# A depthwise convolution on TensorE: 8 shifts of 16 channels per stationary, even and odd tokens apart

## The diff under test

The input of the depthwise convolution is stored to DRAM with even and odd tokens apart. The 128 rows of a stationary are now 8 shifts (4 shifts of a token pair, 2 phases) of 16 channels, and its 32 columns are 16 channels times 2 phases of the output. Four steps of 8 tokens for each of 8 groups of channels make 32 matmuls of 256 columns for a chunk. The output then has the two phases on different partitions, so the sums of the LayerNorm are taken for each phase with its own stationary (8 matmuls of 256 columns for every chunk; before, 4 of 512 for two chunks). The result H is stored to DRAM (`tscr`) and loaded back with channels on partitions and the even tokens ahead of the odd ones; `proj_out` puts the tokens in order as it adds to X. Loads of `gscr` have 8 groups of 268 elements (1024 rows of 536 bytes for a chunk of 512 tokens) in place of 4 groups of 540 (512 rows of 1080 bytes). The eviction and the Silu are two instructions of half width each. Cut to its core:

```diff
-    gscr = nc.dram_tensor("gscr", [D, GW], BF16).ap()
+    gscr = nc.dram_tensor("gscr", [8, 2, 128, GW // 2], BF16).ap()
+    tscr = nc.dram_tensor("tscr", [5, 8, 65536], BF16).ap()
...
-        def proj_out(slabs_, t, l):
+        def proj_out(slabs_, t, l, split=False):
             n = TN[t]
             s_ = 1 if t == 4 else 0
             for oc in range(8):
@@ -993,7 +995,13 @@
                     return [(pb.ap[:, 0:n], wv[:, k, (oc % 4) * 128:(oc % 4 + 1) * 128], H[t][:, k, :], k == 0, k == 7,
                              sl.keys() + hc_(t, k), pb.keys()) for k in range(8)]
                 PE(f, sl.keys() + hk(t), pb.keys(), 8 * MMC * n / 512)
-                DVE("scalar_tensor_tensor", lambda oc=oc, pb=pb: (X[t][:, oc, :], pb.ap[:, 0:n], gate(l, 0, oc, s_), X[t][:, oc, :], ALU.mult, ALU.add),
+                def fx(oc=oc, pb=pb):
+                    xv, pv = X[t][:, oc, :], pb.ap[:, 0:n]
+                    if split:
+                        xv = xv.rearrange("q (n p) -> q p n", p=2)
+                        pv = pv.rearrange("q (p n) -> q p n", p=2)
+                    return (xv, pv, gate(l, 0, oc, s_), xv, ALU.mult, ALU.add)
+                DVE("scalar_tensor_tensor", fx,
                     pb.keys() + gkeys(l, 0) + [("X", t, oc)], [("X", t, oc)], c_dve(n, "stt"), bias=EVB)
...
         def conv_mixer(l, tiles):
             i2 = l // 2
             lay = Layout()
-            GRW = 540
+            GRW = 268
             NG = 3
             y_p = lay.pool("y", 8, 512, 7, True)
-            dwt_p = lay.pool("dwt", 1, 256)
-            c_p = lay.pool("c", 6, 256, 5, True)
-            grep_p = lay.pool("grep", NG, 2 * GRW)
+            c_p = lay.pool("c", 7, 256, 6, True)
+            grep_p = lay.pool("grep", NG, 4 * GRW)
             dgw_p = lay.pool("dgw", 8, 512)
-            dwt = buf(dwt_p, "dwt", "f")
-            DMA("sp", "dwt", lambda: [(dwt.ap[:, 0:256], dwT[:, i2 * 256:(i2 + 1) * 256])], [], dwt.keys(), 128 * 256 * 4)
+            dwt = buf(f_p, "dwt", "f")
+            DMA("sp", "dwt", lambda: [(dwt.ap[:, 0:512], dwT[:, i2 * 512:(i2 + 1) * 512])], [], dwt.keys(), 128 * 512 * 4)
             dg = [buf(dgw_p, "dgw", "bf") for _ in range(8)]
 
             def build_dg(c):
                 def f():
                     d4 = dwt.ap.rearrange("p (c x) -> p c x", c=8)
-                    return (dg[c].ap.rearrange("p (x m) -> p x m", m=32), IDB.unsqueeze(1).broadcast_to([128, 32, 32]),
-                            d4[:, c, :].unsqueeze(2).broadcast_to([128, 32, 32]), ALU.mult)
+                    return (dg[c].ap.rearrange("p (x m h) -> p x m h", m=16, h=2), IDB.unsqueeze(1).unsqueeze(3).broadcast_to([128, 32, 16, 2]),
+                            d4[:, c, :].rearrange("p (x h) -> p x h", h=2).unsqueeze(2).broadcast_to([128, 32, 16, 2]), ALU.mult)
                 DVE("tensor_tensor", f, CK + dwt.keys(), dg[c].keys(), 1.15)
 
...
-                    DVE("scalar_tensor_tensor", lambda sg=sg, pa=pa, g=g: (g.ap[:, 0:n], sg.ap[:, 0:n], 1.0, pa.ap[:, 0:n], ALU.add, ALU.mult),
+                    DVE("scalar_tensor_tensor", lambda sg=sg, pa=pa, g=g: (g.ap[:, 0:n].rearrange("q (p n) -> q n p", p=2), sg.ap[:, 0:n].rearrange("q (n p) -> q n p", p=2), 1.0,
+                                                                              pa.ap[:, 0:n].rearrange("q (n p) -> q n p", p=2), ALU.add, ALU.mult),
                         pa.keys() + sg.keys(), g.keys(), c_dve(n, "stt"), bias=EVB)
-                    DMA("sp", lambda g=g: "g%d" % g.slot, lambda c=c, g=g: [(gscr[c * 128:(c + 1) * 128, gcol(T0[t]):gcol(T0[t]) + n], g.ap[:, 0:n])],
+                    DMA("sp", lambda g=g: "g%d" % g.slot, lambda c=c, g=g: [(bass.AP(tensor=gscr.tensor, offset=c * 256 * (GW // 2) + gcol(T0[t]) // 2 - 1,
+                                                                                    ap=[[GW // 2, 128], [128 * (GW // 2) + 1, 2], [1, n // 2]]),
+                                                                            g.ap[:, 0:n].rearrange("q (p n) -> q p n", p=2))],
                         g.keys(), [("Gd", c, t)], 128 * n * 2)
+
+            before = {tiles[i + 1]: tiles[i] for i in range(len(tiles) - 1)}
...
             def chunk(t, c, pst, ys, yfs):
                 n = TN[t]
@@ -1353,45 +1365,47 @@
                     rd = [("Gd", c, 4)]
                 else:
                     rd = [("Gd", c, tj) for tj in range(max(0, t - 1), min(3, t + 1) + 1)]
-                w = n + 28
-                q0 = gcol(T0[t]) - HALF
+                nh = n // 2
+                w = nh + 12
 
                 def fl():
-                    gv = gr.ap.rearrange("p (j x) -> p j x", j=4)
-                    return [(gv[32 * s4:32 * s4 + 32, :, 0:w],
-                             gscr[c * 128:(c + 1) * 128, q0 + s4:q0 + s4 + w].rearrange("(j m) t -> m j t", j=4)) for s4 in range(4)]
-                DMA("sp", lambda: "gr%d" % gr.slot, fl, rd + [("gpad",)], gr.keys(), 128 * 4 * w * 2, cost=1.85, pieces=4)
+                    gv = gr.ap.rearrange("p (j x) -> p j x", j=8)
+                    e0 = (gcol(T0[t]) - HALF - 1) // 2
+                    return [(gv[32 * a:32 * a + 32, :, 0:w],
+                             gscr[c, :, :, e0 + a:e0 + a + w].rearrange("h (m j) t -> (h m) j t", j=8)) for a in range(4)]
+                DMA("sp", lambda: "gr%d" % gr.slot, fl, rd + [("gpad",)], gr.keys(), 128 * 8 * w * 2, cost=1.85, pieces=4)
                 py = ps("py", parts=1)
 
                 def f():
-                    gv = gr.ap.rearrange("p (j x) -> p j x", j=4)
-                    d4 = dg[c].ap.rearrange("p (j r m) -> p j r m", j=4, m=32)
+                    gv = gr.ap.rearrange("p (j x) -> p j x", j=8)
+                    d4 = dg[c].ap.rearrange("p (j r m) -> p j r m", j=8, m=32)
                     lst = []
-                    for r in range(8):
-                        for j in range(4):
-                            lst.append((py.ap[32 * j:32 * j + 32, 0:n], d4[:, j, r, :], gv[:, j, 4 * r:4 * r + n], r == 0, r == 7,
-                                        dg[c].keys() + gr.keys(), py.keys()))
+                    for x in range(2):
+                        for r in range(4):
+                            for j in range(4):
+                                lst.append((py.ap[32 * j:32 * j + 32, x * nh:(x + 1) * nh], d4[:, 4 * x + j, r, :], gv[:, 4 * x + j, 4 * r:4 * r + nh], r == 0, r == 3,
+                                            dg[c].keys() + gr.keys(), py.keys()))
                     return lst
-                y = buf(y_p, "y", "f")
-                PE(f, dg[c].keys() + gr.keys(), py.keys(), 8 * 0.216 * n / 512)
+                y = buf(y_p, "y", "f", parts=2)
+                PE(f, dg[c].keys() + gr.keys(), py.keys(), max(0.87 * n / 512, 0.8))
                 yf = buf(c_p, "ybf", "bf")
                 yq = buf(c_p, "ysq", "bf")
-                bd = vec("bdw", i2 * 8 + c, i2 * 8 + c + 1)
-                ACT("Identity", lambda: (y.ap[:, 0:n], py.ap[:, 0:n], {"bias": bd, "scale": 1.0}), py.keys() + VK, y.keys(), n, 1, bias=EVB)
+                for x in range(2):
+                    bd = vec("bdw", (i2 * 8 + c) * 2 + x, (i2 * 8 + c) * 2 + x + 1)
+                    ACT("Identity", lambda x=x, bd=bd: (y.ap[:, x * nh:(x + 1) * nh], py.ap[:, x * nh:(x + 1) * nh], {"bias": bd, "scale": 1.0}), py.keys() + VK, [y.k(x)], nh, 1, bias=EVB)
                 ACT("Square", lambda: (yq.ap[:, 0:n], y.ap[:, 0:n], {}), y.keys(), yq.keys(), n)
                 DVE("tensor_copy", lambda: (yf.ap[:, 0:n], y.ap[:, 0:n]), y.keys(), yf.keys(), c_dve(n, "2x"))
                 ys.append(y)
                 yfs.append((yf, yq))
-                if c % 2 == 1:
-                    (f0, q0_), (f1, q1_) = yfs[c - 1], yfs[c]
-
-                    def fst():
-                        return [(pst.ap[32 * i:32 * i + 32, 0:n], ONES[:, :], b_.ap[:, 0:n], c == 1, c == 7,
-                                 [("ones",)] + b_.keys(), [pst.k(i)]) for i, b_ in enumerate((f0, q0_, f1, q1_))]
-                    PE(fst, [("ones",)] + f0.keys() + q0_.keys() + f1.keys() + q1_.keys(), pst.keys(), 0.23 * n / 512)
+
+                def fst():
+                    return [(pst.ap[32 * i:32 * i + 32, 0:nh], EVOD[i % 2], b_.ap[:, x * nh:(x + 1) * nh], c == 0 and x == 0, c == 7 and x == 1,
+                             CK + b_.keys(), [pst.k(i)]) for x in range(2) for i, b_ in enumerate((yf, yf, yq, yq))]
+                PE(fst, CK + yf.keys() + yq.keys(), pst.keys(), 0.23 * n / 512)
 
             def ln(t, pst, ys):
-                n = TN[t]
+                nt = TN[t]
+                n = nt // 2
                 hi = buf(b_p, "hi", "bf")
...
                 for c in range(8):
                     y = ys[c]
-                    DVE("tensor_tensor", lambda y=y: (y.ap[:, 0:n], y.ap[:, 0:n], m.ap[:, 0:n], ALU.subtract), y.keys() + m.keys(), y.keys(), c_dve(n))
```

(77 more changed lines are left out.)

## The program it belongs to

```python
def conformer_conv(h, w_pw1, w_dw, b_dw, ln_g, ln_b, w_pw2):
    a = h @ w_pw1
    a1, a2 = jnp.split(a, 2, axis=-1)
    g = a1 * jax.nn.sigmoid(a2)
    y = conv(g, w_dw, padding=15, groups=D_MODEL) + b_dw     # width 31, one filter per channel
    mu, var = mean(y), mean(square(y - mu))                  # over the 1024 channels
    y = (y - mu) * rsqrt(var + eps) * ln_g + ln_b
    y = y * sigmoid(y)
    return y @ w_pw2

x = x + g1 * conformer_conv(modulated_rms_norm(x))
x = x + g2 * (square(relu(h2 @ w1)) @ w2)                    # h2: modulated_rms_norm(x)
```

## Where the time went without the edit

| | before |
|---|---|
| median time, us | 3064.43 |
| time of the profiled execution, us | 3063.49 |
| its span, us | 3061.9 |
| spans of the eight cores, us | 3048.6 to 3061.9 |
| PE / DVE / ACT busy | 96% / 61% / 39% |
| PE's share of the chain that ended last | 85% |
| DMA packets, MB | 139967, 213.39 |
| loads from gscr (SyncE's queue), median issue to landing, us | 3.5 |
| stores to gscr, median issue to landing, us | 1.8 |

### Profiler output for the unedited kernel

How to read it: one execution, slowest core, us unless ns; L and a number is a source line. 1 busy time by engine, 2 the same in 40 slices (tenths; PEclk the granted TensorE clock), 3 DMA queues, 4 the chain that set the end, 5 groups by cost and what they waited for, 6 DMA issues and landing times.

```text
span 3061.9 us, 42999 instructions; the slowest of 8 cores (3048.6 to 3061.9 us)
## 1 busy us (share of the span) xinstructions
PE 2931.8 (96%) x18239; PEld 1378.0 (45%) x18239; DVE 1881.7 (61%) x2941; ACT 1200.8 (39%) x1857; POOL 287.1 (9%) x545
## 2 busy tenths in 40 slices
PE   3889999999999989999999999999999999999998
PEld 1434455555454434555554433444444443444443
DVE  1555766666764467666668556765668346766667
ACT  3757611111465565111117567211117357411114
POOL 2001111111000101111100000011110010100000
PEclk9999999999999999999999999999999999999999
DMA  9507344433144753334422022254342473323102
GB/s 194 117 15 111 51 65 69 67 58 56 28 81 109 141 116 48 66 60 78 70 35 42 15 42 44 42 94 72 56 70 48 110 146 82 49 39 52 28 14 110
DMA packets 139967, 213.39 MB, mean 70 GB/s; under 512 B 18304, under 2 KB 66176, under 8 KB 139136
## 3 DMA queue, kind: packets, MB, share of 16 engines
q0 software_dynamic: 77904, 141.27, 29.4%
q1 hardware_dynamic: 61872, 69.38, 8.6%
HBM read 334.26 MB, written 17.56 MB: 115 GB/s over the span
## 4 chain that ended last, share of the span: by engine, by line
PE 85%; ACT 5%; DMA 5%; DVE 3%; SPq 1%; issue 0%; POOL 0%; DVEq 0%; ACTq 0%; POOLq 0%
PE ps L158 85%; ACT ARENA L158 3%; DVE ARENA L158 2%; DMA ARENA<-gscr 2%; ACT H L158 1%; DMA wr<-w_u 1%; DVE X L158 1%; DMA X<-xp 1%; DMA wr<-w_mod 1%; SPq L158 1%; DVE H L158 0%; ACT L158 0%; POOL wr L158 0%; DMA outp<-ARENA 0%; POOL CONSTB L158 0%
## 5 line engine op out<-in xcount | busy, mean ns | idle before, releaser
L158 PE MATMUL ps<-H,wr 128*128 128x512 bf16 (+1 forms) x7280 | 1539.8, 369 | 14.0 <-ACT ARENA L158 7.7
L158 ACT ACTIVATE ARENA<-ps 128x512 f32<-128x512 f32 (+4 forms) x939 | 586.1, 639 | 1516.0 <-PE ps L158 1506.9
L158 PEld LDWEIGHTS ps<-H,wr 128*128 128x128 bf16 x7280 | 702.5, 98 | 795.8 <-issue 29.8
L158 DVE SCALAR_TENSOR_TENSOR X<-ps,MODV,X 128x512 f32<-128x512 f32 (+1 forms) x1296 | 901.6, 719 | 160.0 <-PE ps L158 92.5
L158 PE MATMUL ps<-ARENA,wr 128*128 128x512 bf16 (+1 forms) x4608 | 962.3, 367 | 0.0
L158 DVE TENSOR_TENSOR ARENA<-ARENA 128x512 bf16<-128x512 f32 (+3 forms) x729 | 472.0, 661 | 572.0 <-ACT ARENA L158 571.9
L158 PEld LDWEIGHTS ps<-ARENA,wr 128*128 128x128 bf16 x4608 | 449.6, 98 | 495.2 <-issue 3.8
L158 PE MATMUL ps<-ARENA 128*32 128x512 bf16 (+3 forms) x3044 | 233.1, 360 | 37.7 <-DMA ARENA<-gscr 17.2
L158 POOL DMA_DIRECT2D wr<-w x256 | 135.7, 551 | 1240.9 <-PE ps L158 1240.5
L158 ACT ACTIVATE H<-ARENA,AB 128x512 bf16<-128x512 f32 (+1 forms) x296 | 192.8, 692 | 51.3 <-DVE ARENA L158 50.6
L158 DVE SCALAR_TENSOR_TENSOR ARENA<-X,AB,ARENA 128x512 f32<-128x512 f32 (+1 forms) x296 | 198.8, 712 | 12.8 <-ACT ARENA L158 8.9
(11 more groups left out here) (47 smaller groups left out, 706.1 us busy)
## 6 DMA issues: line engine op xcount, KB each, us to landing
wr<-w POOLq DMA_DIRECT2D x256, 256.0 KB, 7.0
wr<-w_mod POOLq DMA_DIRECT2D x192, 256.0 KB, 10.2
ARENA<-gscr SPq DMA_DIRECT2D x256, 135.0 KB, 3.5
wr<-pw POOLq DMA_DIRECT2D x48, 256.0 KB, 6.9
gscr<-ARENA SPq DMA_DIRECT2D x65, 128.0 KB, 1.8
X<-xp SPq DMA_DIRECT2D x4, 2048.0 KB, 14.9
outp<-ARENA SPq DMA_DIRECT2D x32, 256.0 KB, 2.1
ARENA<-ropet SPq DMA_DIRECT2D x8, 512.0 KB, 5.4
```

Source lines behind the costliest of these rows:

```text
L158: ins = getattr(e, it[1])(*it[2], **it[3])
```

## A guess before measuring

TensorE was taken to bound the convolution stages, so matmul time saved would come off the end: 3064 minus 48 on TensorE plus 12 of DMA waiting gives 3028 us, range 2998 to 3068.

## Measured

Run time went up by 3.5%.

| | before | after |
|---|---|---|
| median time of all four runs, us | 3064.05 | 3171.61 |
| undisturbed runs, us | 3063.66 to 3064.43 | 3169.66 to 3173.36 |
| span of the profiled execution, us | 3061.9 | 3168.3 |
| PE busy, us | 2931.8 | 2927.6 |
| DVE busy, us | 1881.7 | 1987.3 |

The change makes the kernel slower: the ratio of after to before is 1.0348, with a 95% interval of 1.0334 to 1.0361.

What follows compares the result with a forecast made beforehand.

Steps and rivals of the forecast that it cites:

- The strided operands on DVE fall into idle time: DVE in the convolution stages: strided operands, like the extra half-width ACT instructions, fall into idle time; no us added.
- 12 us more of waiting: TensorE's waits on DMA: finer gathers and the store and load of H, round trip mostly hidden, add 12 us.
- The saving on TensorE: TensorE's matmuls in all: convolution minus 60, context minus 2, sums plus 14, together minus 48 us.
- as predicted (28): LayerNorm sums on TensorE: 512 half-width matmuls at 54 ns take 28 us, plus 14 over 13.8.
- as predicted (5): Context matmuls on TensorE: half as wide, they may drop from 7.9 to about 5 us, minus 2.
- not 63: The 2048 convolution matmuls on TensorE: at 31 ns each they take 63 us where they took 123.0, minus 60.
- The figure of 31 ns each: Price per 256-column convolution matmul, from the context tile's 256 matmuls in 7.9 us, applied to all 2048.
- The case named for "slower": SyncE's blocked queue and half-length packets add 70 to 90 us of waits, about 3095 us; slower by over 2% 0.08.

## Looking back

### Why the prediction was wrong

The prediction was 3028 us, 36 less than before; the kernel took 3171.61 us against 3064.05. The main cause, and the largest single one, is a thing that the prediction waved through: the gating instruction on DVE writes its bf16 output with even and odd tokens apart, walked in token order, so that it jumps 512 bytes to and fro at every element. It takes 2.43 us in place of 0.69. Taken out of the changed kernel, by walking the output in order, it gives back 57 of the 107 us (3113 us). Put alone into the kernel before, it costs about 80 us: the slowest core takes 3139 to 3150 us at a granted clock of 0.985 or more, against 3059 to 3065. The other 50 us are the DMA side, whose price outweighs the saving on TensorE: without the store and load of H and with half of the gathers, the kernel with the ordered write takes 3047 us.

- **"The strided operands on DVE fall into idle time" is the step that failed.** DVE did have idle time: it is busy for 28 of 50 us in the stretch where PE is busy for only 39. But the instruction stands between two groups of matmuls: PE can't write the PSUM bank again before DVE has read it. Its length counted, not DVE's share. At 0.69 us it ended in time; at 2.42 us PE stood still for 0.94 us of every 4.56 in `glu`, and PE's waits for DVE went from 13.3 to 79.8 us.
- The prediction also took all strided operands alike. Measured, float32 reads at every second element cost nothing (691 ns), 2-byte writes 4 bytes apart cost 731 ns, and only the write with a 512-byte jump at each element cost 2428 ns, against 687 ns in order. The order of two loops decided it. The Trainium skill, in "Vector Engine (DVE) Microarchitecture Reference", section 5.2 (Measured stream behaviour on trn2), has a stream of 4-byte words whose output hops 4 KiB at every element at 1.71 ns a column, or steps 24 words at every element at 2.50 to 2.51, against 1.054 contiguous, and says that hops between runs of two adjacent words are free. By those figures my estimate for 512 columns is 0.9 to 1.3 us; the direction agrees with this trace, the size doesn't, since 2432 ns are 4.75 ns a column, and the measurement decides. By the same rule the read of the float32 tanh at every second element, runs of one word, should have been slow, and at 691 ns it was not.
- **The clock was not in the sum.** In the first convolution layer of the changed kernel PE was busy for 39 to 42 of 50 us, and from the second stretch on the granted clock read 0.87 to 0.93, so a part of that time ran at 1.2 and not at 2.4 GHz; the kernel before had 0.97 to 1.00. The projection matmuls that nothing touched went from 1446.0 to 1472.6 us. About half of that is the slow write's: with the write in order they took 1459.6 us, and with the write alone 1457.7. From 900 to 950 us, where 7.9 of PE's 11.0 us of waiting were for DVE, the clock stayed at 1.00, and with the write in order the whole kernel's clock was 0.977, hardly above the 0.975 of the change. It was 0.981 without the store and load of H as well, and 0.986 with half of the gathers besides. So most of the fall in clock doesn't come from the write; what keeps it under 0.992 even then is open.
- **"12 us more of waiting" for the DMA side was far too small.** With the write in order, leaving out the store and load of H gave 17 us and halving the gathers on top of that another 49. PE's waits for the gathers rose from 17.2 to about 40 us; of the 49, 30 were such waits and 15 were shorter matmuls. The DMA share of a stretch of 50 us in the convolution layers reached 0.93, and 0.99 with the write in order, where it had been at 0.75 at most.
- **The saving on TensorE was 48 us in the sum, and less came.** The sums cost 28.3 us, as predicted (28). The context matmuls took 4.8 us, as predicted (5). The 2048 convolution matmuls took 77.1 us and not 63: 74.7 with the ordered write, 67.5 with half of the gathers. The figure of 31 ns each came from a group before which PE waited 0.0 us, in a stretch with a granted clock of 1.00. With the store and load of H and half of the gathers left out and the write in order the kernel took 3047 us, 16 less than before, and PE's busy time was 2895.0 us, 37 less.
- **The case named for "slower"**, SyncE's queue and short rows giving 3095 us, pointed at a real cost of the DMA side: without the slow write the kernel takes 3113 us. It was given a chance of 0.08, and it left out the write on DVE, which cost as much again.

What stays open: whether the gathers cost more for the number of their rows or for something else. Cutting the rows in two in the kernel before, with the bytes kept, gave a ratio of 1.0026 (0.9988 to 1.0064), 12 us by the medians, too little to explain 49 us. In the changed kernel each issue of a gather also holds SyncE's queue for 593 ns (median) where it was 429; with half of the groups it was 430 again. That the queue's time is the cause was not tried by itself.

### What to carry to other kernels

When a layout change makes an instruction strided, look at the loop order of its output: walk it as the output lies and stride the inputs, and price the instruction at another length before calling it free. An engine at half load can still set the pace if its instruction sits between the matmuls that fill a PSUM bank and those that fill it next; read the waits of that stage, not the share. A change that halves matmul work while it keeps the bytes of its loads raises the load on the DMA side per microsecond; where TensorE already waits for those loads, some of the gain goes back, and matmuls that nobody touched can get longer (here 1446.0 to 1459.6 us with the write in order, at a granted clock of 0.977 where it was 0.992). And before the slowest core of a run is read as the price of an edit, compare its clock with that of the other cores, stage by stage: here it would have put 20 us too much on the write.

### What the runs showed of the hardware that was not expected

- A DVE scalar_tensor_tensor of 128x512, float32 in and bf16 out, took 691 ns with its inputs read at every second element, 731 ns with its output written at every second element, and 2427 to 2432 ns with its output jumping 512 bytes at every element; contiguous it took 687 ns. With 256 columns and a jump of 256 bytes it took 1382 ns against 417. A tensor_tensor of 128x1024 took 1222 ns with an innermost loop of 32 and 1216 ns with one of 2, its output in order.
- Pauses of 0.94 us in every 4.56, with some others 11.0 of 50 us, left the granted clock at 1.00 from 900 to 950 us. With the same matmuls over the whole kernel the slow write made PE busy for 2945.0 us at a clock of 0.989, and it was 2931.8 us at 0.992 without. A core of the same execution whose clock was 0.73 to 0.84 from 50 to 300 us, before any slow write, had 2980.2 us.
- An issue of a gather with 8 groups for a partition, its DRAM side in two separate halves of 16 rows of channels, holds SyncE's queue for 593 ns; with 4 groups it is 430 ns, and with 8 groups from equally spaced rows it is 448 ns.
